# The 64-token weight units multiplied unsplit in column tiles, and the first projections reordered

### Which function is being tuned?

```python
def first_block(x, c, ...):
    shift, scale, gate = jnp.split(jax.nn.silu(c) @ w_ada + b_ada, 3, axis=-1)
    h = rmsnorm(x, g_pre) * (1.0 + scale) + shift
    rq, rk, rv, rg, nq, nkv, ngl, ng = jnp.split(h @ w_in, offsets, axis=-1)
    ret = retention(rq, rk, rv, positions) * jax.nn.silu(rg)
    att = nsa(nq, nkv, ngl, positions, ...) * jax.nn.silu(ng)
    y = rmsnorm(jnp.concatenate([ret, att], axis=-1) @ w_out, g_post)
    return x + gate * y

def compress(t, pe, w1, w2):          # inside nsa, for keys and for values
    blocks = t[:, cidx] + pe          # 31 blocks of 32 tokens, 2 groups
    return jax.nn.silu(flat(blocks) @ w1) @ w2    # w1 is 2048 x 256

def second_block(x, mem, ...):
    ...                               # convolution, attention, memory attention
    x = x + merged @ w_o
    a, b = jnp.split(rmsnorm_2(x, g_ffn) @ w_up, 2, axis=-1)    # 2 x 2816 wide
    a = causal_dwconv3(a, ffn_conv_w, ffn_conv_b)
    return x + (jax.nn.silu(a) * b) @ w_down                    # 2816 x 1024
```

### What was edited?

- UB, DN and H units are no longer split. TensorE multiplies the raw float32 weights with float32 activations of 64 columns; even row blocks go to the first 64 partitions of the result bank and odd ones to the other 64 (column tiles), and the step that follows adds the two, as it added the packed halves.
- The packing of the activations of these units goes, as does the split of the compression's blocks (step cmv).
- RV comes before NQ, and the four H units stand between RV and NQ. Three of them get slots of their own, which the gate weights of the first block leave free.
- Chunks 10 and 11 of the gate, the high and low copies of the keys, and the steps cmv, hid and kct are placed elsewhere; the attention steps begin a beat later within RQ and no longer have RV's beats.
- Splits are made up to four units ahead, over the split units alone.

```diff
-    ("N1", 2560, 512), ("N2", 3072, 280), ("NQ", 2048, 512), ("RQ", 0, 512), ("RK", 512, 512),
-    ("RV", 1024, 512), ("NG", 3352, 512), ("RG", 1536, 512)]
+    ("N1", 2560, 512), ("N2", 3072, 280), ("RV", 1024, 512), ("NQ", 2048, 512), ("RQ", 0, 512),
+    ("RK", 512, 512), ("NG", 3352, 512), ("RG", 1536, 512)]
...
+SPLIT_AHEAD = 4
+HIDDEN_SLOTS = [9, 10, 11]
...
-                            between=hidden_units if name == "NQ" else None)
+        if name == "NQ":
+            hidden_units()
+        b0[name] = pl.panel(name, [("w_in", 512 * i, c0, n) for i in range(2)], base=[0, 4], n=n)
...
-    pl.cmv = step(b0["NQ"], kind="cmv")
-    nop(b0["NQ"] + 1)
-    nop(b0["NQ"] + 3, 0)
-    nq = pl.second["NQ"]
-    nop(nq - 1, 0)
-    step(nq, mid=True, kind="hid")
-    step(nq, kind="kct")
+    nop(b0["RV"], 0)
+    nop(b0["RV"] + 1)
+    pl.cmv = step(b0["RV"] + 3, kind="cmv")
+    nq = b0["NQ"]
+    step(nq, kind="hid")
+    nop(nq + 1, 0)
+    step(nq + 2, mid=True, kind="kct")
+    nop(nq + 3)
+    nop(nq + 4)
...
-    spread(pl, todo, b0["RQ"] + 1, 0, b0["NG"] + 2, 0, also)
+    spread(pl, todo, b0["RQ"] + 2, 0, b0["NG"] + 2, 0, also)
...
-    ring, pl.raw_slot = [2, 3, o % 2, 1 - o % 2], [u % 2 for u in range(o)]
+    pl.direct = {b["u"] for b in pl.beats if b["name"] in ("H", "UB", "DN")}
+    pl.nth_split = [sum(p not in pl.direct for p in range(u)) for u in range(nu)]
+    h = pl.hidden_unit
+    pl.raw_slot = [u % 2 for u in range(h)] + HIDDEN_SLOTS + [(u - len(HIDDEN_SLOTS)) % 2
+                                                              for u in range(h + len(HIDDEN_SLOTS), o)]
+    ring = [2, 3, 1 - pl.raw_slot[-1], pl.raw_slot[-1]]
...
-    pl.w_slot = [u % 2 for u in range(h)] + [h % 2, 5, 1 - h % 2, h % 2]
-    pl.w_slot += [(1 - h % 2 + u) % 2 for u in range(o - h - 4)]
+    pl.w_slot = [None if u in pl.direct else pl.nth_split[u] % 2 for u in range(o)]
...
-        at = pl.w_prev[u] + 1 if h < u < h + 6 and u != h + 1 else u - 1 if u <= o else o - 1 if u == o + 1 else o if u <= o + 4 else pl.w_prev[u] + 1
-        pl.split_at.setdefault(first_beat[at] if u != h + 1 else first_beat[h - 1] + 2, []).append(u)
+        if u in pl.direct:
+            continue
+        at = max(p for p in range(u) if p not in pl.direct) if u <= o else o - 1 if u == o + 1 else o if u <= o + 4 else max(pl.w_prev[u] + 1, u - SPLIT_AHEAD)
+        pl.split_at.setdefault(first_beat[at], []).append(u)
...
-        pack_c = a_hi[:, 8:16].rearrange("p k n -> p (k n)").rearrange("p (v m n) -> p v m n", v=2, m=16)
...
-        pack_h = a_hi[:, 4:6].rearrange("p k n -> p (k n)").rearrange("p (k n) -> p k n", n=2 * OWN)
-        pack_act = a_hi[:, 6:8].rearrange("p k (b n) -> p k b n", n=2 * OWN)
+        raw_ring += [halves(view(a, 8)) for a in (16, 24, 32)]
+        own_x2 = part(82, 0, 8 * OWN, "p (k t) -> p k t", t=OWN)
+        own_act = part(68, 0, 8 * OWN, "p (s b t) -> p s b t", s=2, b=4)
         fold = part(76, 0, OWN)
-        hi_ring = [w_hi[:, 0], w_hi[:, 1], a_hi[:, 8:12], a_hi[:, 12:16], a_hi[:, 4:8], a_lo[:, 8:12]]
-        lo_ring = [w_lo[:, 0], w_lo[:, 1], a_lo[:, 8:12], a_lo[:, 12:16], a_lo[:, 4:8], a_lo[:, 12:16]]
+        hi_ring = [w_hi[:, 0], w_hi[:, 1], a_hi[:, 8:12], a_hi[:, 12:16], a_hi[:, 4:8]]
+        lo_ring = [w_lo[:, 0], w_lo[:, 1], a_lo[:, 8:12], a_lo[:, 12:16], a_lo[:, 4:8]]
...
+                    if p in pl.direct:
+                        wait_beat(sp, pl.unit_end[p])
+                    elif p is not None:
                         for half in range(2):
                             wait_lo(sp, p, half)
-                    if u - OU in EARLY_SLOTS:
+                    if r > 8:
+                        sp.wait_ge(ada_used, r)
...
-                    if u == units_of("NQ")[1] + 1:
+                    if u == units_of("NQ")[0]:
                         pool.wait_ge(keys_high, 1)
                         nc.gpsimd.tensor_tensor(k_lo, ncT, k_hi.bitcast(F32), ALU.subtract).then_inc(keys_split, 1)
                         pool.wait_ge(keys_split, 1)
+                    elif u == units_of("NQ")[1] + 1:
...
-                    wait_lo(pe, b["u"], 0)
+                    wait_raw(pe, b["u"])
                     if b["first"]:
                         pe.wait_ge(h_taken, 2 * NT)
-                        wait_taken(pe, pl.cmv)
-                    wh, wl = (r[pl.w_slot[b["u"]]].rearrange("p k (a n) -> p (k a) n", a=2) for r in (hi_ring, lo_ring))
-                    dst = po[:, 256 * b["v"]:256 * b["v"] + 256]
+                        pe.wait_ge(rows_ready, count["rows"][pl.cmv])
+                    wv = raw_ring[pl.raw_slot[b["u"]]].rearrange("p h (k n) -> p h k n", k=4)
                     for i in range(8):
                         if i == 4:
                             for k in b["mid"]:
                                 step(k)
-                            wait_lo(pe, b["u"], 1)
-                        m = b["m0"] + i
-                        for z, y in enumerate((wh, wl)):
-                            mm = pe.matmul(dst, pack_c[:, b["v"], m], y[:, i], start=m == 0 and z == 0,
-                                           stop=m == 15 and z == 1)
+                        m, e = b["m0"] + i, DH * (i % 2)
+                        mm = pe.matmul(po[e:e + DH, 256 * b["v"]:256 * b["v"] + 256],
+                                       cmv[:, b["v"], m].rearrange("p g n -> p (g n)"), wv[:, i // 4, i % 4],
+                                       start=m < 2, stop=m >= 14)
...
-                    packed = b["name"] in ("UB", "DN")
-                    dst = bank[slice(0, P) if packed else rows_of(b), 0:n]
                     if b["name"] == "UB" and b["g"] == 0 and b["first"]:
-                        pe.wait_ge(pack_ready, 2)
-                        pe.wait_ge(pack_lo_ready, 2)
+                        pe.wait_ge(x2_turned, 2)
                     last = len(b["kts"]) - 1
+                    if direct:
+                        wv = raw_ring[pl.raw_slot[b["u"]]].rearrange("p h (k n) -> p h k n", k=2)
+                        for i, (a, q) in enumerate(b["kts"]):
+                            if i == (last + 1) // 2:
+                                for k in b["mid"]:
+                                    step(k)
+                            st = own_x2[:, a - OWN_H] if b["name"] == "UB" else own_act[:, b["g"] % 2, a]
+                            mm = pe.matmul(bank[OWN * (i % 2):OWN * (i % 2) + OWN, 0:n], st, wv[:, q // 2, q % 2, 0:n],
+                                           start=b["first"] and i < 2, stop=b["last"] and i >= last - 1)
+                        mm.then_inc(beat_done, 1)
+                        return
+                    wh, wl = hi_ring[pl.w_slot[b["u"]]], lo_ring[pl.w_slot[b["u"]]]
+                    dst = bank[rows_of(b), 0:n]
                     for i, (a, q) in enumerate(b["kts"]):
                         if i == (last + 1) // 2:
                             for k in b["mid"]:
                                 step(k)
-                        if (b["unit_first"] or packed) and q == 2:
+                        if b["unit_first"] and q == 2:
                             wait_lo(pe, b["u"], 1)
-                        if packed:
-                            st = pack_h[:, a - OWN_H] if b["name"] == "UB" else pack_act[:, b["g"] % 2, a]
-                            for z, y in enumerate((wh, wl)):
-                                mm = pe.matmul(dst, st, y[:, q, 0:n], start=b["first"] and i == 0 and z == 0,
-                                               stop=b["last"] and i == last and z == 1)
-                            continue
...
-                    elif kind == "cmv":
-                        act.wait_ge(rows_ready, count["rows"][k])
-                        done(A(pack_c[:, :, :, 0:DH].rearrange("p v m n -> p (v m) n"),
-                               cmv.rearrange("p v m g n -> p (v m) (g n)"), ACT.Copy), probs_ready, "p")
...
+                        if s["src"] == "x2":
+                            k8 = s["kt"] - OWN_H
+                            A(own_x2[:, k8:k8 + 4], own_turned(s)[:, :, 0:OWN], ACT.Copy).then_inc(x2_turned, 1)
                         done(A(own_hi[:, s["kt"]:s["kt"] + 4, 0:R], own_turned(s), ACT.Copy,
                                scale=0.5 if s["src"] == "merged" else 1.0), high_taken, "h")
-                        if s["src"] == "x2":
-                            A(pack_h[:, s["kt"]:s["kt"] + 4, 0:OWN], own_hi[:, s["kt"]:s["kt"] + 4, 0:OWN].bitcast(F32),
-                              ACT.Copy).then_inc(pack_ready, 1)
...
-                    if name == "NQ" and b["last"] and b["j"] == 0:
+                    if name == "RV" and b["first"] and b["j"] == 3:
...
-                            wait_beat(act, max(b["b"] for b in beats if b["name"] == "H"))
...
-                        done(ins, rows_ready, "s")
-                        link(V.tensor_tensor(pair_sum, ident[:, 0:DH], ident[:, DH:P], ALU.add))
+                        link(ins)
```

(78 more changed lines are left out.)

### Where does the old version spend its time?

The page is one execution under the profiler, slowest core; times in us unless marked ns, Lnnn a source line. Parts: engine busy times, 40 slices in busy tenths (PEclk is TensorE's granted clock), DMA queues, the critical chain, the costliest instruction groups (busy, mean ns, idle before and its releaser), DMA issues.

```text
span 778.0 us, 9920 instructions; the slowest of 8 cores (769.1 to 778.0 us)
## 1 busy us (share of the span) xinstructions
PE 672.9 (86%) x3421; PEld 518.9 (67%) x3421; DVE 542.3 (70%) x1021; ACT 408.9 (53%) x673; POOL 29.7 (4%) x22
## 2 busy tenths in 40 slices
PE   0399877887997999999999999999879898988895
PEld 0378765776876888887888877787534554555673
DVE  2687666674755746636757468555987689799996
ACT  2773343722334344542244677436766666797771
POOL 0000002600000000000000220000000000000000
PEclk9978877786897999999999999999999998999887
DMA  8995643101011011001107636638783889999950
GB/s 231 342 334 173 204 150 129 55 0 55 1 55 54 2 54 56 34 22 55 55 1 216 216 140 207 216 110 261 271 311 127 274 269 326 346 320 324 329 209 13
DMA packets 22993, 127.40 MB, mean 164 GB/s; under 512 B 2944, under 2 KB 3200, under 8 KB 11424
## 3 DMA queue, kind: packets, MB, share of 16 engines
q1 hardware_dynamic: 19120, 115.56, 43.8%
q10 hardware_dynamic: 3536, 10.94, 5.1%
q0 software_dynamic: 288, 0.28, 0.2%
HBM read 123.36 MB, written 2.36 MB: 162 GB/s over the span
## 4 chain that ended last, share of the span: by engine, by line
PE 51%; DVE 26%; ACT 7%; issue 7%; DMA 7%; SPq 0%; DVEq 0%; ACTq 0%
PE pj L1160 32%; DVE w_lo L888 7%; PE po L1407 6%; DVE a_lo L888 5%; DMA arena<-in_ada_t 3%; PE pt L1362 3%; DMA arena<-in_b_gate 2%; DVE arena L1820 2%; ACT w_hi L1453 2%; PE pt L1311 1%; PE sc L1227 1%; DVE arena L1993 1%; PE sc L1331 1%; PE sc L1246 1%; DMA raw<-in_weights 1%
## 5 line engine op out<-in xcount | busy, mean ns | idle before, releaser
L1160 PE MATMUL pj<-w_hi,a_hi 128*128 128x512 f32 (+2 forms) x492 | 208.2, 423 | 13.6 <-DVE w_lo L888 7.6
L1160 PE MATMUL pj<-w_hi,a_lo 128*128 128x512 f32 (+2 forms) x492 | 197.5, 401 | 0.0
L1160 PE MATMUL pj<-w_lo,a_hi 128*128 128x512 f32 (+2 forms) x492 | 196.9, 400 | 0.0
L888 DVE TENSOR_TENSOR w_lo<-raw,w_hi 128x1024 fp32r<-128x1024 f32 x88 | 104.5, 1225 | 34.4 <-ACT w_hi L1453 33.3
L1160 PEld LDWEIGHTS pj<-w_hi,a_hi 128*128 128x128 f32 (+1 forms) x492 | 94.7, 193 | 34.3 <-DVE w_lo L888 9.5
L1160 PEld LDWEIGHTS pj<-w_hi,a_lo 128*128 128x128 f32 (+1 forms) x492 | 94.2, 191 | 24.4 <-issue 0.4
L1453 ACT ACTIVATE w_hi<-raw 128x1024 fp32r<-128x1024 f32 x88 | 89.9, 1053 | 37.7 <-DMA raw<-in_weights 17.4
L1160 PEld LDWEIGHTS pj<-w_lo,a_hi 128*128 128x128 f32 (+1 forms) x492 | 94.9, 193 | 18.2 <-issue 0.4
L1507 ACT ACTIVATE arena<-sc,nmax 128x512 f32<-128x512 f32 (+5 forms) x76 | 40.6, 537 | 95.9 <-DVE nmax L2010 49.5
L1407 PE MATMUL po<-arena 128*128 128x64 f32 (+2 forms) x400 | 54.4, 283 | 17.3 <-ACT arena L1597 12.5
L888 DVE TENSOR_TENSOR a_lo<-arena,a_hi 128x1024 fp32r<-128x1024 f32 x56 | 65.9, 1220 | 0.6 <-ACT a_hi L1453 0.2
(11 more groups left out here) (281 smaller groups left out, 986.8 us busy)
## 6 DMA issues: line engine op xcount, KB each, us to landing
raw<-in_weights SPq DMA_DIRECT2D x52, 1024.0 KB, 6.5
arena<-in_weights SPq DMA_DIRECT2D x45, 1024.0 KB, 9.9
arena<-in_ada_t SPq DMA_DIRECT2D x12, 1024.0 KB, 21.1
arena<-in_x ACTq DMA_DIRECT2D x4, 512.0 KB, 13.9
arena<-in_x ACTq DMA_DIRECT2D x1, 2048.0 KB, 12.9
x_rows<-arena ACTq DMA_DIRECT2D x4, 512.0 KB, 3.7
arena<-in_mem ACTq DMA_DIRECT2D x1, 1024.0 KB, 13.2
arena<-in_b_gate ACTq DMA_DIRECT2D x6, 136.0 KB
```

Source lines behind the costliest of these rows:

```text
L888: return V.tensor_tensor(lo[:, z].rearrange("p k n -> p (k n)"), raw_ring[pl.raw_slot[u]][:, half], hi[:, z].rearrange("p k n -> p (k n)") ...
L1160: mm = pe.matmul(dst, st[x], mv[y], start=b["first"] and i == 0 and z == 0, stop=b["last"] and i == last and z == 2)
```

### How long did it take before?

| | value |
|---|---|
| time, median of 3 runs | 780.16 us (778.46 to 781.52) |
| the profiled execution | 779.85 us, span 778.0 us |
| TensorE (PE) busy | 672.9 us, 86% |
| VectorE (DVE) busy | 542.3 us, 70% |
| ScalarE (ACT) busy | 408.9 us, 53% |
| moved by DMA | 127.40 MB, mean 164 GB/s |
| granted clock, median of each die | 0.947 and 0.916 of full speed |
| the low parts, L888 on DVE | 1225 ns each for weights |
| the high parts, L1453 on ACT | 1053 ns each for weights |

### What was predicted before the run?

The bound differs by stage: TensorE at a low clock with waits around the compression, VectorE and transfers in the feed-forward, VectorE in the tail. 780 - 8 - 4 - 9 + 7 = 766, rounded up to 767 us; range 751 to 785.

### What happened to the run time?

Faster: a run takes 1.0% less time than it did.

The kernel after the change took 772.13 us (median of 7 runs, 771.78 to 776.41), the kernel before 781.52 us in the same comparison (7 runs, 778.19 to 783.71). The ratio is 0.9896, with a 95% interval of 0.9862 to 0.9931: faster by about 1%. In some executions one die has a lower granted clock and the kernel takes longer; a ratio is of the runs without that, medians and ranges are of all runs.

A forecast was written before the change was run, and what follows sets the result against it.

The forecast's parts named there:

- The tail: The last 26 us, where nearly nothing is transferred: should lose 8 to 10 us, without splits or VectorE backlog.
- The transfers: Feed-forward stretch, 655 to 752 us: weights still have to come, so only 3 to 4 of 97 us can go.
- The price of an unsplit product: TensorE, per two row blocks: 0.50 us with overlapping column halves against 0.46 for two split passes, so about nothing.
- column halves that do not overlap: Strongest opposing case: 84 products cost 45 us more TensorE work, kernel ends near 793 us; chance of slower 0.18.
- The compression: Around 100 to 135 us: loaded ahead and without its split chain, it should lose 7 to 8 us.
- The denser attention steps: Stretch 135 to 300 us: 44 steps in about 25 places instead of 43 wait more, costing an estimated 7 us.

The follow-up runs named there:

- the kernel with the first part alone: The kernel after, with UB and DN units split and packed again; new order, unsplit H units and moved steps stay: 779.19 us, ratio 0.9951.

### Why was the prediction right, though most of its terms were mis-sized?

**The outcome.** Predicted were 767 us, with a range of 751 to 785; measured were 772.1 us, a ratio of 0.9896 (0.9862 to 0.9931). The main cause of the win is VectorE's backlog at the end: behind the last weight packet the kernel needed 26.7 us before and 14.1 us after. With the UB and DN units alone unsplit, it took 772.4 us (ratio 0.9874) with the first part as it was; with VectorE's time for these units put back, on data that nobody reads, 9.8 us of the 11.5 us of the last part came back and the kernel took 777.9 us (ratio 0.9968), although its last part started 4.5 us earlier than in the profiled execution after the change. The part of the change ahead of that, alone, measured a ratio of 0.9951 with an interval (0.9881 to 1.0021) that holds 1.

**The tail, predicted at 8 to 10 us.** Under-sized: 12.6 us. The reason was the one given: the last units need no split, and VectorE comes to the product of each feed-forward group at once, where it had stood behind three splits in a row. The granted clock of the window from 752 us to the end was 0.75 before and 0.95 after; how much of the 12.6 us is the clock's was not taken apart.

**The transfers, predicted at 3 to 4 us.** The bound was right, but nothing was gained. From the first w_up product to the last weight packet the kernel took 81.6 us before and 82.6 after, and the DMA share stayed at 0.95 to 0.96. VectorE lost 34 us of its 91.5 us of work there, and the stretch did not get shorter: the weights set its length.

**The price of an unsplit product, predicted at 0.50 us with overlap.** Near: six products ran in 2.74 us, 0.46 each, as much as the two packed passes. The overlap carries it. With all blocks in one column tile a product took 0.91 to 0.94 us, the last part 121.3 us instead of 97.0, and the kernel 789.3 us, near the 793 us that the prediction gave for column halves that do not overlap. The Trainium skill, in "TensorE: Matmul & The Clock Gate", section "Measured speedup vs the span model", gives 2.38 times for three tiles side by side in the columns; here two tiles gave 2.0 times. That page speaks of tiles of 32 columns, these have 64.

**The compression, predicted at 7 to 8 us.** Under-sized, on the good side. The four H units and NQ took 51.9 us before and 37.8 after, 14.1 less; in a kernel with only the first part of the change 35.6. The prediction counted ScalarE's one wait of 7.13 us for a unit. It left out the second half of NQ, behind the H units: from its first product to RQ it took 23.4 us before and 13.2 after (medians over the cores). On the slowest core before, TensorE was idle for only some 5 us of that, behind small steps of the compression; its clock there was 0.69 to 0.81. The prediction read that clock and counted nothing for its return. After the change H and NQ took 38.4 to 41.1 us on the four cores with a clock of 0.79 to 0.81 there and 34.3 to 34.7 on the three at 1.0, so a part of the 14.1 us goes with the clock; how large a part was not taken apart.

**The denser attention steps, predicted at 7 us.** This term came out at about half its true size. With RV counted wherever it stands, the attention stretch grew by 15.2 us (13.1 in the kernel with the first part alone, where RV took 22.4 us at full clock instead of 24.6). The kernel before with nothing changed but the density of its attention steps lost 12.8 us in that stretch, and had a ratio of 1.0215 (1.0135 to 1.0295). The estimate took the 16 us in which TensorE did nothing as a measure of how much could be lost. But what projection products had hidden was no idle time at all: each step ends in a chain of maximum, exponential, transposition and copy, and two steps without projection products between them lay it bare. 19 of the 25 places held two steps. The product with the values waited for ScalarE's copy 8 times and 12.5 us before, 19 times and 21.9 us after.

**Together.** By the medians of the cores: 14.1 us won at the compression, about 1 us on the way there, 15.2 us lost in the attention, 11.5 us won in the last part, some 11 us in all; the spans differ by 11.6. In these executions the first part as a whole won nothing: the last part starts at 668.5 us in both (at 662.8 in the kernel with the first part alone, at a higher clock). The prediction had 8 won, 7 lost and 13 won, and a similar sum, 14 us. That the sum came out better than its terms is luck. In the first part the errors of 6 and 8 us went against each other; in the last part the transfers gave 1 us back instead of the 4 won, and the tail won 12.6 instead of 9. The device time moved by 9.4 us, 2 us less than the median of the cores: it is that of the slowest core, and which die has the lower clock differs between the two profiled executions (after, the medians of the dies were 767.9 us at clock 0.931 and 762.7 at 0.957). That these 2 us are the clock's alone was not shown.

**What the change left lying.** With H, UB and DN unsplit, but RV back behind RK so that the attention steps have its eight beats, the kernel took 761.3 us, a ratio of 0.9741 (0.9665 to 0.9817). The unsplit units did well everywhere. Beside that kernel, the new order won 7 to 9 us at the compression and lost 17 to 19 us in the attention.

### What carries over to other kernels?

Where transfers bound a stretch and a second engine is full beside them, relieving that engine shortens what comes behind the last transfer, not the stretch: price the tail by that engine's queue at the end. A panel of independent products between dependent steps is not free to move, even if no engine is idle there: count how many steps will stand without work between them, and charge each the part of its chain that is laid bare. A move and a removal in one change are best timed apart, as here the move gave back what the removal had won at the compression.

### What did the runs show of the hardware?

- A float32 product of 128 x 64 by 128 x 512 took 0.91 to 0.94 us alone and 0.46 us when two ran in the two column halves; a pass of the faster float32 form took 0.23 us (twelve in 2.77 us before), so the unsplit product costs four passes. The Trainium skill, in "FP8 and Floating Point Precision", section "TensorE Precision Notes", lists four passes through the array for true FP32, and the traces agree. Two passes on 128 packed columns and one float32 product in a column half therefore cost TensorE the same, and the choice is made by the other engines.
- A stream of 1 MB weight units kept its pace, within 1.4 us, whether VectorE was busy 94% or 59% of the window from 655 to 752 us: it took 81.6 us to the last packet before, 82.6 after, and 83.0 with only UB and DN unsplit.
